# Top-k attention in bursts of two key tiles, rope evacuated by plane, values dealt between rows

**Trace summary.** One profiled execution on the slowest core, in us unless ns is written; L12 is line 12 of the kernel. 1 busy time (PEld: TensorE's weight loads), 2 busy tenths in 40 slices (PEclk: granted clock), 3 DMA queues, 4 the chain that ended last, 5 costly groups with the idle time before them and its releaser, 6 DMA issues.

```text
span 3174.2 us, 40055 instructions; the slowest of 8 cores (3157.9 to 3174.2 us)
## 1 busy us (share of the span) xinstructions
PE 2955.5 (93%) x15216; PEld 1277.7 (40%) x15216; DVE 1728.3 (54%) x2683; ACT 1399.3 (44%) x1890; POOL 391.8 (12%) x710
## 2 busy tenths in 40 slices
PE   7999898978899989999888999989999999999997
PEld 2444333433334433433322444534444445544443
DVE  2115898448889987922388413562127414675116
ACT  3111366644466666657666414751110215763114
POOL 0000033111111211200110001210010001110000
PEclk9999999999999999999999999999999999999999
DMA  7458643565533325452554644644368844557333
GB/s 137 80 101 172 143 72 75 122 121 151 122 60 73 68 44 89 82 111 71 128 122 106 132 82 81 146 88 83 74 139 184 178 74 100 156 146 150 71 66 83
DMA packets 166414, 339.97 MB, mean 107 GB/s; under 512 B 55120, under 2 KB 77392, under 8 KB 166224
## 3 DMA queue, kind: packets, MB, share of 16 engines
q0 software_dynamic: 55168, 189.36, 35.8%
q1 hardware_dynamic: 111056, 148.05, 15.6%
HBM read 463.78 MB, written 62.91 MB: 166 GB/s over the span
## 4 chain that ended last, share of the span: by engine, by line
PE 74%; DVE 11%; ACT 7%; issue 4%; DMA 3%; POOL 0%; SPq 0%; DVEq 0%; ACTq 0%; POOLq 0%
PE pp L1244 74%; DVE hn L1658 3%; ACT eX L1498 2%; DVE I L1658 1%; DVE mk L1663 1%; DMA QA<-fm_s 1%; DVE t L1655 1%; ACT eO L1498 1%; DVE ptmp L1655 1%; DVE act L1655 1%; ACT L1498 1%; ACT rdo L1498 1%; DMA vO<-vs 1%; DVE stg L1756 1%; DMA h<-xT 1%
## 5 line engine op out<-in xcount | busy, mean ns | idle before, releaser
L1244 PE MATMUL pp<-hn,w 128*128 128x512 bf16 x7232 | 1644.0, 383 | 57.5 <-DVE hn L1658 25.8
L1244 PEld LDWEIGHTS pp<-hn,w 128*128 128x128 bf16 x7232 | 694.6, 98 | 948.6 <-issue 76.0
L1244 PE MATMUL pp<-act,w 128*128 128x512 bf16 x2816 | 656.9, 381 | 12.9 <-DVE h L1658 6.7
L1655 DVE TENSOR_TENSOR act<-sg,pp 128x512 bf16<-128x512 f32 x352 | 240.0, 685 | 642.7 <-PE pp L1244 625.3
L1498 ACT ACTIVATE sg<-pp 128x512 f32<-128x512 f32 x416 | 247.2, 596 | 731.6 <-PE pp L1244 725.2
L1244 PEld LDWEIGHTS pp<-act,w 128*128 128x128 bf16 x2816 | 254.2, 98 | 339.4 <-issue 51.4
L1498 ACT ACTIVATE eX<-pp 128x1024 bf16<-128x1024 f32 (+1 forms) x270 | 254.4, 966 | 187.0 <-PE pp L1244 185.9
L1498 ACT ACTIVATE sq<-h 128x1024 bf16<-128x1024 f32 x144 | 151.6, 1056 | 405.4 <-DVE h L1658 229.8
L1658 DVE SCALAR_TENSOR_TENSOR hn<-h,gsb,rstd 128x512 bf16<-128x512 f32 x256 | 174.7, 745 | 78.6 <-ACT rstd L1498 78.6
L1658 DVE SCALAR_TENSOR_TENSOR h<-pp,h 128x512 f32<-128x512 f32 x128 | 88.1, 689 | 220.5 <-PE pp L1244 219.3
L1658 DVE SCALAR_TENSOR_TENSOR I<-rb,WI,I 128x512 f32<-128x512 f32 (+3 forms) x280 | 187.8, 671 | 21.8 <-ACT rb L1498 14.4
(11 more groups left out here) (115 smaller groups left out, 2271.7 us busy)
## 6 DMA issues: line engine op xcount, KB each, us to landing
w<-ffn_a_wg POOLq DMA_DIRECT2D x44, 512.0 KB, 7.0
w<-ffn_a_wu POOLq DMA_DIRECT2D x44, 512.0 KB, 8.6
w<-ffn_b_wg POOLq DMA_DIRECT2D x44, 512.0 KB, 6.5
w<-ffn_b_wu POOLq DMA_DIRECT2D x44, 512.0 KB, 8.6
w<-ffn_a_wd POOLq DMA_DIRECT2D x32, 512.0 KB, 7.5
hs<-h SPq DMA_DIRECT2D x32, 512.0 KB, 5.3
h<-hs SPq DMA_DIRECT2D x32, 512.0 KB, 7.7
w<-ffn_b_wd POOLq DMA_DIRECT2D x32, 512.0 KB, 7.1
```

The lines of the kernel that those rows point to most:

```text
L1244: return pe.op(eng.matmul(out, lhsT=lhsT, rhs=rhs, start=start, stop=stop))
L1655: return dve.op(eng.tensor_tensor(out=out, in0=a, in1=b, op=op))
```

**Old kernel.**

| what | value |
|---|---|
| median of three runs | 3178.65 us (3177.34 to 3185.2) |
| the profiled execution's own time | 3175.74 us |
| its span (slowest core; cores 3157.9 to 3174.2) | 3174.2 us |
| TensorE busy (PE) | 2955.5 us, 93% |
| VectorE busy (DVE) | 1728.3 us, 54% |
| ScalarE busy (ACT) | 1399.3 us, 44% |
| matmuls of the rows and gates, pp<-hn,w | 7232, 1644.0 us, idle before them 57.5 us |
| score matmuls of the top-k attention, pp<-QA,KA | 272, 53.4 us, idle before them 39.3 us |
| rope products, t<-pp,rope | 136, 159.8 us, mean 1216 ns |
| mask products, eX<-eX,mT | 136, 95.7 us, mean 718 ns |
| mean granted TensorE clock of the cores | 0.981 to 0.983 |

**Computes.**

```python
def dsa_attention(q, k, v, q_idx, k_idx, w_idx, top_k):       # layer 0; k, v shared over 8 heads
    def block(args):                                          # 128 queries at a time
        ...
        rel = jax.nn.relu(jnp.einsum('bqhd,bsd->bqhs', qib.astype(f32), k_idx32))
        iscore = jnp.einsum('bqhs,bqh->bqs', rel, wb.astype(f32)) * idx_scale
        iscore = jnp.where(causal[None], iscore, NEG_INF)
        _, sel = lax.top_k(iscore, top_k)                     # top_k = 256
        ks = gather(k, sel)
        vs = gather(v, sel)
        s = jnp.einsum('bqhd,bqkd->bqhk', qb, ks).astype(f32) * scale
        valid = (sel <= qpos[None, :, None])[:, :, None, :]
        pr = jax.nn.softmax(jnp.where(valid, s, NEG_INF), axis=-1)
        return jnp.einsum('bqhk,bqkd->bqhd', pr.astype(vs.dtype), vs)

def apply_rope(x, cos, sin):
    ...
    x1, x2 = jnp.split(x.astype(f32), 2, axis=-1)
    return jnp.concatenate([x1 * c - x2 * s, x2 * c + x1 * s], axis=-1).astype(x.dtype)

# layer 0: h += 0.5 swiglu; h += even_mixer (top-k attention || differential attention);
#          h += 0.5 swiglu; h += gate * (p @ ple_proj)
# layer 1: the same with odd_mixer: q, k, v = h @ w_in, rope on q and k, then
#          softmax mixture of three dilated windows (128,1), (512,4), (2048,16)
```

**Modification.**

- The key tiles of the top-k attention are listed by `bursts` in place of `delayed`: two score steps in a row, then up to four value steps at the next turn, with at least four tiles in between. Successive score tiles use the banks 4, 5 and 0, 1 in turn; before, all used 4, 5. The projection's steps have the banks 2 and 3 in both stages.
- A row item takes one bank for each of its two planes of 128 rows in place of a pair for both. VectorE multiplies a plane by cosine and sine in one instruction as soon as that plane is summed; before, both planes by the cosine and then both by the sine, after the fourth step.
- `odd_rows_values`, which lists the values between the row items, replaces `odd_proj` in the first odd projection too, and deals them in whole pairs.
- In the even projection the load of the second half's queries (QL) is listed ahead of the values of the first chunk.
- The weights of a row item are issued no earlier than the start of the item three before it.

```diff
--- before.py
+++ after.py
@@ -24,8 +24,8 @@
 NEXB = 6
 NEXA = 7
 LAG = 2
-BEHIND = 3
-PAUSE = 3
+BEHIND = 4
+PAUSE = 1
 
 EVEN_ITEMS = [("QI", 0), ("QI", 1), ("QI", 2), ("QI", 3), ("KI", 0), ("KA", 0), ("QA", 0), ("QA", 1), ("QA", 2),
               ("QA", 3), ("KB", 0), ("KB", 1), ("KB", 2), ("KB", 3), ("QB", 0), ("QB", 1), ("QB", 2), ("QB", 3)]
@@ -160,8 +160,8 @@
     a, b = 2 * h, 2 * h + 1
     yield ("RT", 0, h)
     yield ("VM", 0, h)
+    yield from first
     yield from even_values(h, a)
-    yield from first
     yield from late
     for n, s in rope_items(0, h):
         yield s
@@ -191,27 +191,6 @@
         yield ("SQ", 0, c, k2)
 
 
-def odd_values(h, c):
...
-def odd_proj(h, late, spill, first=()):
-    a, b = 2 * h, 2 * h + 1
-    yield ("RT", 1, h)
-    yield ("VM", 1, h)
-    yield from odd_values(h, a)
-    yield from first
-    yield from late
-    for n, s in rope_items(1, h):
-        yield s
-        yield from spill.get(n, ())
-    yield from spill.get("end", ())
-    yield from odd_values(h, b)
-
-
 def odd_rows_values(h, late, spill):
     a, b = 2 * h, 2 * h + 1
     yield ("RT", 1, h)
@@ -220,12 +199,15 @@
     yield from halves[:8]
     yield from late
     done, items = 8, 0
-    for n, s in rope_items(1, h):
+    for n, s in chain(rope_items(1, h), [("end", None)]):
+        if s is None:
+            yield from spill.get("end", ())
+            continue
         yield s
         yield from spill.get(n, ())
         if s[0] == "J" and s[5] == 3:
             items += 1
-            want = 8 + (len(halves) - 8) * items // 16
+            want = 8 + (len(halves) - 8) * items // 16 // 2 * 2
             yield from halves[done:want]
             done = want
 
@@ -284,31 +266,34 @@
         yield [s]
 
 
-def delayed(segs, behind, pause):
+def bursts(segs, behind, pause, room):
 
     flat_e = [s for seg in segs for s in seg[0]]
     flat_v = [(s, s == seg[1][0], seg[2] if s == seg[1][-1] else []) for seg in segs for s in seg[1]]
     due = []
-    n = done = held = 0
+    n = done = held = turn = 0
     while done < len(flat_v):
         group = []
-        while done < len(flat_v) and len(group) < 2:
+        count = 0
+        while done < len(flat_v) and count < 4:
             s, first, ends = flat_v[done]
-            if first and done and held < pause and n < len(flat_e) and n - done < NEXA - 1:
+            if first and done and (held < 1 or (held < pause and n < len(flat_e) and n + 2 - done <= room)):
                 held += 1
                 break
-            if min(n, len(flat_e)) - done < (behind if n < len(flat_e) else 1):
+            if n < len(flat_e) and n - done < behind:
                 break
             held = 0
             group.append(s)
-            due += [(n + k, x) for k, x in ends]
+            due += [(turn + k, x) for k, x in ends]
             done += 1
+            count += 1
         due.sort(key=lambda x: x[0])
-        while due and due[0][0] <= n:
+        while due and due[0][0] <= turn:
             group.append(due.pop(0)[1])
-        if n < len(flat_e):
-            group.append(flat_e[n])
-        n += 1
+        if n + 2 - done <= room:
+            group += flat_e[n:n + 2]
+            n = min(n + 2, len(flat_e))
+        turn += 1
         yield group
     for _, s in due:
         yield [s]
@@ -349,7 +334,7 @@
         segs.append(([("AE", i, j) for j in range(i + 1)], [("AV", i, j) for j in range(i + 1)],
                      [(0, ("AF", i)), (1, ("AG", i)), (2, ("AH", i))]))
     ahead = 2 if h else 4
-    for g in delayed(segs, BEHIND, PAUSE):
+    for g in bursts(segs, BEHIND, PAUSE, NEXA):
         out = []
         for s in g:
             out.append(s)
@@ -470,17 +455,18 @@
     yield ("BL", 0, 0)
     yield ("BL", 0, 1)
     yield from dealt(down_steps(0, 0, 1, 1), diff_groups(0), 16)
-    yield ("RING", (0, 1, 2, 3))
+    yield ("RING", (2, 3))
     yield from spread(even_proj(1, late_norm(1, 1), joined(quarters(("HL", 0, 0), 9, 18, 27, 36), {40: [("IL", 1)]},
                                                             quarters(("HL", 1, 0), 45, 54, 63, 72), {58: [("MBL", 0)]}), [("QL", 0)]), topk_groups(0), 0.2, 0.96)
+    yield ("RING", (0, 1, 2, 3))
     yield from weave(chain(wout_steps(0, 0, 2), gate_steps(0, 1, 0, late_norm(2, 0)), down_steps(0, 1, 0, 3),
                            ple_steps(0, 0, 4, late_norm(3, 0)), gate_steps(1, 0, 0, late_norm(4, 0))), search_steps(1))
     yield ("RING", (2,), 1)
     yield ("BL", 1, 0)
     yield ("BL", 1, 1)
     yield from dealt(down_steps(1, 0, 0, 5), diff_groups(1), 16)
-    yield ("RING", (0, 1, 2, 3))
-    yield from spread(odd_proj(0, late_norm(5, 0), joined(quarters(("HL", 2, 0), 9, 18, 27, 36), quarters(("HL", 3, 0), 45, 54, 58, 63),
+    yield ("RING", (2, 3))
+    yield from spread(odd_rows_values(0, late_norm(5, 0), joined(quarters(("HL", 2, 0), 9, 18, 27, 36), quarters(("HL", 3, 0), 45, 54, 58, 63),
                                                            {"end": [("MBL", 1)]})), topk_groups(1), 0.05, 0.97)
     yield ALL
     yield from wout_steps(0, 1, 2)
@@ -493,7 +479,6 @@
     yield from ple_steps(0, 1, 4, late_norm(3, 1))
     yield from within(gate_steps(1, 0, 1, late_norm(4, 1)), {12: [("MOL", 0)]})
     yield from down_steps(1, 0, 1, 5)
-    yield ("RING", (6, 7), None, (0, 2, 4))
     yield from odd_rows_values(1, late_norm(5, 1), joined(quarters(("HL", 0, 1), 9, 18, 27, 36), quarters(("HL", 1, 1), 45, 54, 58, 63)))
     yield ALL
     yield ("OL", 1, 0)
@@ -541,7 +526,6 @@
         self.tile = {}
         self.ring = ALL[1]
         self.norm = None
-        self.rows = (0, 2, 4, 6)
         self.turn = {}
 
     def up(self, sem, *key, by=1):
@@ -635,17 +619,20 @@
 
 def with_weights(base):
 
-    tiles, final = [], {}
+    tiles, begin, final = [], {}, {}
     for n, s in enumerate(base):
         for t in weight_tiles(s):
             if t not in final:
                 tiles.append(t)
+                begin[t] = n
             final[t] = n
     after = {}
     pos = -1
     for k, t in enumerate(tiles):
         if k >= NSLOT:
             pos = max(pos, final[tiles[k - NSLOT]])
+        if t[0] == "j" and t[3] > 2:
+            pos = max(pos, begin[t[:3] + (t[3] - 3,)])
         after.setdefault(pos, []).append(("W", k, t))
     out = []
     for n, s in enumerate(base):
@@ -668,7 +655,6 @@
         if k == "RING":
             A.ring = s[1]
             A.norm = s[2] if len(s) > 2 else None
-            A.rows = s[3] if len(s) > 3 else [b for b in A.ring if b % 2 == 0]
         elif k == "W":
             A.at[("wfree",) + s[2]] = slot_use.get(s[1] % NSLOT, 0)
             A.up(f"w{s[1] % NSLOT}", s[2], by=16)
@@ -785,17 +771,14 @@
             A.h[c, d] = ("res", A.now("res"))
         elif k == "J":
             l, h, m, c, part = s[1:]
-            if part == 0:
-                p = A.next("pair", A.rows)
-                A.take(s, p, p + 1)
-            A.bank[s] = A.bank[s[:5] + (0,)]
+            if part % 2 == 0:
+                A.take(s, A.main())
+            A.bank[s] = A.bank[s[:5] + (part - part % 2,)]
             A.at[("hn",) + s] = A.hn[c % 2]
             A.hnfree[c % 2] = A.up("mm", s)
-            if part == 3:
-                n = A.up("t2", s)
-                A.up("t1", s)
-                for b in A.bank[s]:
-                    A.give(b, ("t2", n))
+            if part % 2:
+                name = "t2" if part == 3 else "t1"
+                A.give(A.bank[s][0], (name, A.up(name, s)))
         elif k == "JA":
             n = A.up("rp", s)
             x = (n - 1) // 2 % 2
@@ -901,7 +884,7 @@
             A.at[("ebuf",) + s] = n % ring
             A.at[("efree",) + s] = A.at["ev", before[n - ring]] if n >= ring else A.now("ev")
             before.append(({"BE": "BN", "AE": "AV", "RE": "RV", "UE": "UV"}[k],) + s[1:])
-            b = 4 if k != "BE" or s[3] % 2 == 0 else 0
+            b = 4 if k in ("RE", "UE") or (n if k == "AE" else s[3]) % 2 == 0 else 0
             A.take(s, b, b + 1)
             A.up("se", s)
             n = A.up("ex", s)
@@ -1334,12 +1317,12 @@
                     l, h, m, c, part = s[1:]
                     hn = HN[c % 2]
                     base = N("hn", s)
-                    b = A.bank[s][part // 2]
+                    b = A.bank[s][0]
                     t, = weight_tiles(s)
                     cols = slice((part // 2) * 128, (part // 2) * 128 + 128)
-                    if part == 0:
+                    if part % 2 == 0:
                         banks_free(s)
-                        weights(t)
+                    weights(t)
                     for q in range(4 * (part % 2), 4 * (part % 2) + 4):
                         pe.wait_ge("hn", base + q + 1)
                         g = mm(bank(b), w256(t)[:, q, cols], hn[:, q, :], q == 0, q == NKC - 1)
@@ -1420,7 +1403,7 @@
                     mm(bank(A.bank[s][0]), ones, sq2[:], True, True).then_inc(sems["m2"], 1)
                 elif k == "AE":
```

(15 more changed lines are left out.)

**Outcome.** The kernel now needs 0.6% more time.

The changed kernel takes 3199.5 us (median of four runs; 3178.0 before): a ratio of 1.006, 95% interval 1.0046 to 1.0074. It is slower by about 21 us; 3154 us had been forecast, in a range of 3135 to 3172.

The account below looks back on a forecast made before the run. TensorE, busy 93% of the span, was taken to set the pace nearly everywhere. Gains of 10 + 18 + 2 less 5 us made 25 us, so 3154 us, range 3135 to 3172, with 0.83 for faster.

Parts of the forecast that it names:

- dealing the values out between the rows levels VectorE's load: Second stage, last part: VectorE, full there at 37.67 of 40 us, is levelled; no separate size given.
- New waits for rope products in the first stage: First stage (even rows): new TensorE waits for rope products, counted as 5 us against the gain.
- An earlier load of QA: Start of first stage: load issued about 10 us earlier, weight loads held back then; gain about 10 us.
- The second stage was to gain 18 us: Odd rows: 18.5 us of exponential waits plus 6 us of changeovers, 24.5 us, of which 18 counted on.
- Waits for weights in the last row stage: Last row stage: a few TensorE waits for weights may go, gaining 2 us.
- The strongest way to the other side: Two banks: VectorE blocks on exponentials, 1.5 us on each of 34 row items, 51 us; about 3201 us; slower given 0.06.

**Why the prediction was wrong.**

The main cause of the slowdown is one load. The output projection of the second half reads MB, the rows of the differential attention, and the load of MB is listed behind the last row step. With the values dealt out between the rows nothing is left behind that place; TensorE stood 21.7 us (18.6 to 23.1 on the eight cores) and ran its next matmuls at the lower clock. With this load moved ahead, nothing else, the kernel took 3170.0 us in place of 3198.7; with it moved behind the values in the kernel before, that one went from 3178.3 to 3195.4 us.

That explains why the kernel became slower, but not the whole miss. The forecast was a gain of 25 us; with the load moved ahead the kernel gains only 8.3 us on the one before. The rest was lost on two sizes, the price of the two banks and the gain in the second stage.

From one kernel to the other, by the runs:

| step | time after it | worth |
|---|---|---|
| kernel before | 3178.3 us | |
| rope by plane (each plane in a bank of its own, in every row stage), values dealt, QA early, weights held back, MB early | 3159.6 us | -18.7 us |
| two banks in place of four for the projection | 3178.1 us | +18.5 us |
| bursts in two pairs of score banks | 3170.0 us | -8.1 us |
| MB behind the last step, as the change has it | 3198.7 us | +28.7 us |

The parts of the first step were not separated by runs. The row with two banks is from another chip, on which the kernel before takes 3179.5 us; allowing for that, the banks cost 17.3 us and the bursts bring 6.9. Beside the changed kernel's own runs the kernel before took 3178.0 us. The times 3159.6 and 3170.0 us rest on two executions each.

The same steps in the traces: length of a stage, from the first value matmul of its projection to the first matmul of the output projection behind it, mean and range over the cores with a clock of 0.974 or more in the profiled execution:

| kernel | first stage | second stage |
|---|---|---|
| kernel before | 140.7 us (138.1 to 144.6) | 198.1 us (196.0 to 200.1) |
| without bursts, four banks, MB early | 127.1 us (125.2 to 131.5) | 195.1 us (193.5 to 195.9) |
| the same with two banks | 140.1 us (138.7 to 142.1) | 196.8 us (196.1 to 199.3) |
| with the bursts too | 141.5 us (138.5 to 143.3) | 191.8 us (190.4 to 192.9) |
| MB late: the changed kernel | 142.6 us (141.2 to 143.1) | 213.5 us (209.3 to 217.6) |

Point by point:

- The forecast said of the second stage that dealing the values out between the rows levels VectorE's load, and left it at that: this is the step that failed. I asked only what it does for VectorE, and not what the values at the end had covered. The diff shows it: the load at "end" stands ahead of the values in the old list, and last in the new one. In the old trace the load is issued at 1744.5 us, 22.9 us before its use. No term of my sum and no rival stood for it; it cost 28.7 us.
- New waits for rope products in the first stage were put at 5 us: the mechanism was right and the size was off. Two single banks cost 18.5 us of time, 13.0 of them in the first stage, with the waits for rope products there at 17.7 us against 0.8 with four banks. From 750 us VectorE was full in that stage, and the banks are what lets TensorE run ahead of it; with two, VectorE too had idle time (19.41 of 25 us busy between 775 and 800 us, 24.85 before). The Trainium skill, Perfetto Trace Analysis, section Optimization Strategy, says that a gap that keeps coming back on the engine that should be full can mean too little SBUF or PSUM for the next tile. By that rule, the trace agrees: 18 such waits in the stage of the changed kernel, none longer than 4.7 us.
- An earlier load of QA was to gain about 10 us at the start of the first stage. The wait for it did go (11.8 to 19.4 us over the cores, to 0.5 us at most), and the first score matmul came 8.2 us sooner after the start of the stage (25.1 us in place of 33.3, means). But with two banks the rest of the stage grew by 10.1 us, and the stage ended no earlier, at 830.2 us against 830.7: a gain ahead of a stretch in which TensorE waits for banks was given back in it. With four banks and no bursts the whole stage was 13.6 us shorter.
- The second stage was to gain 18 us: 18.5 us of waits for exponentials and 6 us of changeovers, less a discount. Both sources did what was said of them: the waits for exponentials fell from 17.6 to 0.5 us, and the score matmuls are 9.2 us less busy over both stages. But 9.0 us more of waits for rope products and 10.7 us for the accumulators' evacuation came in, so that without the late load the stage is only 6.3 us shorter. A likely reason for the second is the pause of one turn in place of three: a block's values ask for the accumulators while VectorE is still copying the block before. That is only argued; no run changed the pause alone.
- Waits for weights in the last row stage were to go, 2 us: they didn't. The row weights are waited for 1.8 us before and 2.1 us after. Without the hold on the weights the time was 3201.2 us, 2.5 us above the changed kernel and within the scatter of both.
- The strongest way to the other side was that with two banks VectorE blocks on a burst's exponentials, 51 us, and came out at 3201 us. The time was near, by luck: two banks and bursts together cost 10.4 us, TensorE's waits for rope products rose by 27 us over both stages, and the late load, which no rival named, makes up the rest.

**What to carry to other kernels.**

When work is moved away from the end of a stage, look for the loads and stores that were listed ahead of it: it was their cover, and the new order leaves them bare. The Trainium skill, DMA: Bandwidth & Descriptors, section Rules for kernel authors, has it as issuing a transfer early and waiting on it late. By that rule, the trace agrees: 22.9 us of lead and no wait before, and after the change a load issued 3.8 us after TensorE was ready for it, and 21.7 us of wait. And count banks before adding a second buffer: two banks taken from a projection that VectorE nearly limits cost 18.5 us, and the bursts that they made room for brought 8.1.

**What the runs showed of the hardware.**

- Two matmuls of 64 rows cost 0.33 us from start to start of what follows, four 0.54 us: some 0.12 us is paid per visit. That it is the changeover between 64-row and 128-row matmuls is an inference. Over 136 score tiles the busy time fell from 53.4 to 44.2 us.
- A product of one PSUM bank, read twice, with cosine and sine took as long as that of two banks with one of them (1218 against 1216 ns).
- After a wait of 21.7 us the first ten matmuls or so ran at 1.2 GHz (1.89 us for four against 1.03), about 2 us in all. In the kernel before with its load late, 13 us of idle time had the same effect; and in the first stage of the changed kernel four matmuls took 1.89 us, at a granted clock of 0.50, after a wait of only 4.25 us for a rope product.
